# A gathered tile's weighted sum moved from VectorE to TensorE, in a two-sequence encoder layer

### What is the reference?

```python
def chunk(xc):                                   # 128 tokens
    q = (xc @ w_query).reshape(TOK_CHUNK, PEER_HEADS, 2, PEER_HALF)
    s1 = jnp.einsum('thd,hkd->thk', q[:, :, 0], sub_keys_1)
    s2 = jnp.einsum('thd,hkd->thk', q[:, :, 1], sub_keys_2)
    v1, i1 = lax.top_k(s1, PEER_TOPK)
    v2, i2 = lax.top_k(s2, PEER_TOPK)
    ...                                          # top 16 of the 256 sums
    experts = e1 * N_KEYS + e2
    g = jax.nn.softmax(vals, axis=-1)
    u = jnp.take(expert_u, experts, axis=0)
    vv = jnp.take(expert_v, experts, axis=0)
    a = gelu(jnp.einsum('td,thkd->thk', xc, u)) * g
    return jnp.einsum('thk,thkd->td', a, vv)
```

### Which lines change?

Each tile now has its own set of hooks. The first three tiles keep VectorE's sum; the fourth uses the functions that the last four tiles use, on all engines. For that TensorE's program gets hooks in the output projection, the transposes and the routing, and an eighth bank, `bank_g`: the fourth tile is summed in `bank_o` and `bank_g`. ScalarE's extra count on `vdiag_ready` moves ahead of the second `attend`, and the waits on it count from the fourth tile on.

```diff
-    def __init__(self, gather, seq):
-        self.gather, self.seq = gather, seq
+    def __init__(self, gathers, seq):
+        self.gathers, self.seq = gathers, seq
...
-            self.gather[2]((NT * self.seq + tile) * GPT + group, pair, group, k % 2, tile % 2)
+            self.gathers[tile][2]((NT * self.seq + tile) * GPT + group, pair, group, k % 2, tile % 2)
...
-        O = Bank("bank_o")
-        BANKS = [PA, XA, PV, XV, *S, O]
-        SUMS = ((O, PV), (S[0], S[1]))
+        O, G = Bank("bank_o"), Bank("bank_g")
+        BANKS = [PA, XA, PV, XV, *S, O, G]
+        SUMS = ((S[0], S[1]), (O, G))
...
-                    pe.wait_ge(vdiag_ready, (n - NT * GPT) * GS + k + 2)
+                    pe.wait_ge(vdiag_ready, (n - (NT - 1) * GPT) * GS + k + 2)
...
-            gather = (gather_begin, gather_front, gather_back, gather_end)
+            def gather_nothing(*args):
+                pass
+
+            nothing = (gather_nothing,) * 4
+            alone = (gather_begin, gather_front, gather_back, gather_end)
...
-            def attend(s):
+            def attend(s, hooks):
                 nonlocal slab_base
+                hook = Hooks(hooks, s - 1)
...
+                hook.begin(3)
+
                 base = slab_base // 2
                 pe.wait_ge(gated, C * (s + 1))
                 with turns(pe, C // 2, t, {"slab": 2, PV: 2}) as i:
...
                         slabs.up()
+                        hook.back(i, j, 3)
                 slab_base += C
...
                 squares_sum(s, 1)
+                for k in range(C, C + 4):
+                    hook.back(0, k, 3)
                 pe.wait_ge(h_ready, 2 * C * s + 2 * C)
                 for tile in range(NT):
...
                             used[bank].up()
+                    hook.back(0, C + 4 + tile, 3)
                 if s + 1 < SEQS:
                     squares_sum(s + 1, 0)
...
-                with turns(pe, HEADS // 2, t, {"slab": 4, PA: 2, XA: 2, S[0]: 2, S[1]: 2}) as i:
+                for i in rounds(bool(hooks), pe, HEADS // 2, t, {"slab": 4, PA: 2, XA: 2, S[0]: 2, S[1]: 2}):
                     for b in range(2):
                         for j, bank in ((0, PA), (1, XA)):
...
                             slabs.up()
+                            hook.back(i * 2, 16 + 2 * b + j, 3)
...
                 slab_base += 2 * HEADS
+                hook.end(3)
...
-            attend(0)
-            attend(1)
-            gather_alone(pe, gather, t, EVERY_SUM)
+            attend(0, None)
+            attend(1, (nothing, nothing, nothing, alone))
+            gather_alone(pe, alone, t, EVERY_SUM)
...
-            attend(1, beside)
             act.activation(pad_a[:, :], eps[:, :], ACT.Copy).then_inc(vdiag_ready, 1)
+            attend(1, (beside, beside, beside, alone))
             gather_alone(act, alone, t, {})
...
-                dve.wait_ge(vdiag_ready, (n - NT * GPT) * GS + 1)
+                dve.wait_ge(vdiag_ready, (n - (NT - 1) * GPT) * GS + 1)
...
-            attend(1, beside)
+            attend(1, (beside, beside, beside, alone))
```

More of the change, by code:

```diff
@@ L137 @@
 class Hooks:
-    def __init__(self, gather, seq):
-        self.gather, self.seq = gather, seq
+    def __init__(self, gathers, seq):
+        self.gathers, self.seq = gathers, seq
     def begin(self, tile):
-        if self.gather:
+        if self.gathers:
             n = NT * self.seq + tile
-            self.gather[0](n, tile % 2, n // 2 + 1)
+            self.gathers[tile][0](n, tile % 2, n // 2 + 1)
     def front(self, base, k, tile):
-        if self.gather:
+        if self.gathers:
             group = 2 * base + k
             last = isinstance(group, int) and group == GPT - 1
-            self.gather[1]((NT * self.seq + tile) * GPT + group, group, k % 2, tile % 2, last)
+            self.gathers[tile][1]((NT * self.seq + tile) * GPT + group, group, k % 2, tile % 2, last)
     def back(self, base, k, tile):
-        if self.gather:
+        if self.gathers:
             group = 2 * base + k
             pair = (NT * self.seq + tile) * GPT // 2 + base + k // 2
-            self.gather[2]((NT * self.seq + tile) * GPT + group, pair, group, k % 2, tile % 2)
+            self.gathers[tile][2]((NT * self.seq + tile) * GPT + group, pair, group, k % 2, tile % 2)
     def front_on(self, n, tile):
@@ L171, in end @@
     def end(self, tile):
-        if self.gather:
-            self.gather[3](NT * self.seq + tile, self.seq, tile, tile % 2)
+        if self.gathers:
+            self.gathers[tile][3](NT * self.seq + tile, self.seq, tile, tile % 2)
 UNITS = (2 * NT, 2, 2)
```

### What did one profiled run look like?

One profiled execution on the slowest core, in us unless ns is written; L12 is line 12 of the kernel. 1 busy time (PEld: TensorE's weight loads), 2 busy tenths in 40 slices (PEclk: granted clock), 3 DMA queues, 4 the chain that ended last, 5 costly groups with the idle time before them and its releaser, 6 DMA issues.

```text
span 5420.7 us, 40805 instructions
## 1 busy us (share of the span) xinstructions
PE 3655.3 (67%) x10774; PEld 1908.5 (35%) x10774; DVE 3026.7 (56%) x6510; ACT 944.7 (17%) x2120; POOL 2656.0 (49%) x2857
## 2 busy tenths in 40 slices
PE   7999998975465566685548643431676666677667
PEld 2556664432243334453413212110222222222222
DVE  1452113029878887777786787888433444443443
ACT  1232221010022222222201101000111111111111
POOL 0000000000066566776766775433776776776776
PEclk9999998997777776787769876665888888888888
DMA  6111111121177778888878887544998998998998
GB/s 234 61 59 54 52 54 41 57 99 46 63 279 263 274 271 287 312 321 303 305 256 315 297 319 271 192 159 140 349 331 305 340 338 319 344 339 320 336 343 305
DMA packets 349603, 1267.57 MB, mean 234 GB/s; under 512 B 54680, under 2 KB 61240, under 8 KB 340000
## 3 DMA queue, kind: packets, MB, share of 16 engines
q0 software_dynamic: 298016, 1084.36, 55.6%
q1 hardware_dynamic: 49728, 176.50, 9.3%
q10 hardware_dynamic: 1728, 5.24, 0.2%
HBM read 1251.11 MB, written 14.84 MB: 234 GB/s over the span
## 4 chain that ended last, share of the span: by engine, by line
POOL 29%; issue 22%; PE 19%; DVE 18%; DMA 10%; ACT 1%; POOLq 1%; DVEq 0%; SPq 0%; ACTq 0%
POOL vrows L577 13%; POOL urows L565 12%; PE bank_pa L623 7%; PE bank_pv L623 5%; DMA vrows<-in_expert_v,experts_now 5%; DMA urows<-in_expert_u,experts_now 4%; DVE vsum L1296 3%; DVE urows L1257 3%; POOL pad_p L544 3%; POOL experts_now L558 1%; PE bank_xa L623 1%; PE bank_xv L623 1%; DMA w<-in_w_ada 1%; DVE region L1694 1%; DVE region L1698 1%
## 5 line engine op out<-in xcount | busy, mean ns | idle before, releaser
L1257 DVE CUSTOM_DVE_ANT_0 urows<-urows,h_tile 128x1024 f32<-128x1024 f32 x1024 | 1243.9, 1226 | 1112.4 <-DMA urows<-in_expert_u,experts_now 1095.1
L577 POOL DMA_INDIRECT vrows<-in_expert_v,experts_now x1024 | 1209.0, 1181 | 272.2 <-issue 233.7
L565 POOL DMA_INDIRECT urows<-in_expert_u,experts_now x1024 | 1106.3, 1080 | 326.3 <-issue 325.1
L553 POOL DMA_DIRECT2D experts_tile<-experts x8 | 5.1, 642 | 1537.9 <-DMA shares<-share 1537.9
L1296 DVE SCALAR_TENSOR_TENSOR vsum<-vrows,weights,vsum 128x1024 f32<-128x1024 f32 x512 | 658.0, 1285 | 172.6 <-DMA vrows<-in_expert_v,experts_now 159.2
L645 PE MATMUL bank_s<-vrows,vdiag 128*128 128x512 f32 x1024 | 556.9, 706 | 253.7 <-DMA vrows<-in_expert_v,experts_now 253.7
L623 PE MATMUL bank_pa<-hT,w 128*128 128x512 f32 x1152 | 565.4, 648 | 225.0 <-DMA w<-in_w_query 159.1
L645 PE MATMUL bank_o<-vrows,vdiag 128*128 128x512 f32 x512 | 331.7, 736 | 317.1 <-DMA vrows<-in_expert_v,experts_now 316.9
L544 POOL TENSOR_TENSOR pad_p<-zeros 1x1 f32<-1x1 f32 x512 | 208.8, 408 | 595.4 <-DVE dots L1257 563.5
L645 PEld LDWEIGHTS bank_s<-vrows,vdiag 128*128 128x128 f32 x1024 | 226.5, 227 | 584.1 <-issue 420.4
L623 PEld LDWEIGHTS bank_pa<-hT,w 128*128 128x128 f32 x1152 | 237.5, 210 | 534.1 <-issue 455.4
(11 more groups left out here) (239 smaller groups left out, 3862.4 us busy)
## 6 DMA issues: line engine op xcount, KB each, us to landing
w<-in_w_heads SPq DMA_DIRECT2D x40, 1536.0 KB, 9.0
w<-in_w_merge SPq DMA_DIRECT2D x16, 1792.0 KB, 8.4
w<-in_w_ada SPq DMA_DIRECT2D x16, 1536.0 KB, 6.4
w<-in_w_query SPq DMA_DIRECT2D x32, 576.0 KB, 3.9
urows<-in_expert_u,experts_now POOLq DMA_INDIRECT x1024, 5.9
vrows<-in_expert_v,experts_now POOLq DMA_INDIRECT x1024, 6.2
w<-in_w_out SPq DMA_DIRECT2D x16, 512.0 KB, 4.6
region<-bias_rows SPq DMA_DIRECT2D x16, 448.0 KB, 5.8
```

What stands on the lines that cost most here:

```text
L565: pool.indirect_dma_start(out=urows[:, k, :], out_offset=None, in_=ins["expert_u"], in_offset=bass.IndirectOffsetOnAxis(ap=now[:, at, k:k ...
L577: pool.indirect_dma_start(out=vrows[:, h * GS + k, :], out_offset=None, in_=ins["expert_v"], in_offset=bass.IndirectOffsetOnAxis(ap=now[:, ...
L1257: dve.tensor_tensor_reduce(urows[:, k, :], urows[:, k, :], h2_tile[:, b, :], 1.0, 0.0, ALU.mult, ALU.add, dots[:, p, k:k + 1]).then_inc(u_ ...
```

### How long did it take before?

| | |
|---|---|
| time, median of 3 | 5413.68 us (5405.15 to 5423.26) |
| profiled execution | 5422.51 us, its span 5420.7 us |
| VectorE busy | 3026.7 us (56%) |
| TensorE busy | 3655.3 us (67%) |
| GpSimd busy | 2656.0 us (49%) |
| VectorE, TensorE, DMA share in 3100 to 3200 us | 76%, 64%, 95% |
| VectorE, TensorE, DMA share in 3500 to 3600 us | 86%, 40%, 53% |
| output projection's matmuls, 3060 to 3210 us | 128 records of 741 ns in the mean |
| ScalarE's table load ahead of a gelu in the routing | 1283 ns |

### What was predicted before the run?

VectorE binds the second sequence's routing, but was to wait on TensorE's chain: 65 to 80 us more there, 10 to 30 in the projection, a few in the transposes against savings; 5510 us, about 95 slower, range 5455 to 5570.

### What happened to the run time?

New time over old: 1.0078, so slower.

The changed kernel takes 5451.79 us (median of 5, 5443.68 to 5455.30) against 5407.44 us before in the same comparison: ratio 1.0078, 95% interval 1.0060 to 1.0096. It is slower, by 44 us in the medians, less than half of the 95 us forecast and just under the forecast range. The profiled execution's span is 5450.0 us against 5420.7.

A forecast was written before the change was run, and what follows sets the result against it.

The forecast's parts named there:

- The main cause: Routing of the second sequence: products, group sums and scores chain in TensorE's program order, so VectorE waits; 8 to 10 us more a head.
- strongest other way: Routing: sums hide under gathers, each head loses 7 us, time falls to about 5355 us; chance of faster 0.07.
- The routing: Second sequence's routing on the fourth tile: an estimated 63 to 65 us a head, 65 to 80 us more over eight.
- the routing itself: VectorE's part of a head without its two groups: 55.4 − 23.9 = 31.5 us.
- ScalarE's link: Between second product and second group's sums: copy, table load, gelu and new diagonal with VectorE's weights, some 3 us.
- The first sums: First group's sums in a head, 16 matmul records on a TensorE that stood idle: 9.3 us.
- the first scores: Half the scores, at the end of a head's chain after the second group's sums: 2 us.
- The output projection: Stage before the routing: TensorE's added sums there were to cost 10 to 30 us more.
- two sets of 16 records: Output projection: TensorE has two sets in turn for each group, 14 to 18 us.
- The 13 us: Output projection before the change: a group took about 13 us under gathers.
- The norm and the transposes: Stage between projection and routing: transposes wait similarly, a few us, against VectorE's savings there.
- The last four tiles: The part behind the routing: its 1,660 us were to stay as they are.

### Why the prediction had the cause and the direction right and the loss twice too large

The main cause of the 44 us lost is the one that the prediction named. In the routing of the second sequence TensorE runs its program in order: query product, first group's sums, second query product, second group's sums, scores. VectorE needs the scores, and makes the groups' weights only after the head before, so it waits for TensorE's whole string. Its waits went from 5.1 to 19.8 us a head, against 10.3 us of sums that it no longer makes, and a head went from 55.4 to 59.4 us. With the scores put ahead of the same sums a head took 47.4 us and the kernel 5336.15 us, 116 us less than the changed kernel; with the routing's groups alone given back to VectorE it took 5402.13 us, the time of before within the interval. The forecast's strongest other way, that the sums hide and a head loses 7 us, is what the order with the scores first does: 8.0 us less a head than before.

The Trainium skill, "PSUM — Partial Sum Buffer", section "Engine vs sequencer instructions", says that matmuls start and complete in program order; the trace agrees, as the scores began at 3518.08 us, with the last of the second group's sums, though ScalarE had copied the second product out by 3510.04 us.

Two terms of the sum failed; both were too large.

- *The routing, forecast 63 to 65 us a head, 65 to 80 us in all.* Measured 59.4 us, and 36.2 us in all. The forecast took the routing itself, a head without its two groups, as 31.5 us, by subtracting one head's 23.9 us of group work from the mean of six heads. In that same head it had taken 29.9 us (3518.10 to 3548.0), and it is 29.8 us in the first head of both profiles, so the subtraction mixed two heads. The forecast gave ScalarE's link between the second product and the second group's sums 3 us, with a table load; it took 1.7 us (3509.40 to 3511.11), with none. The first sums took 8.6 us for 9.3, the first scores 1.1 for 2. Together this is 4.5 us of a head. The forecast then counted eight heads alike. Six full heads lost 4.0 us each, 24 us; the last lost 12.5, because before it had no further dots to make (45.2 us) and the chain is nearly as long without them (57.7 us). The first lost nothing: its groups stand ahead of its top values, and that stage came out 0.2 us shorter.

- *The output projection, forecast 10 to 30 us.* It cost 0.7 us over seven steps. The forecast set 14 to 18 us for two sets of 16 records against about 13 us for a group before. The 13 us is the number that no row bears out: a step had taken (3194.78 − 3095.82)/7 = 14.1 us. The other came out at its low end: with both sets in its program TensorE was 98.9% busy from 3100 to 3200 us, its granted clock 1.00, and a step took (3181.33 − 3081.68)/7 = 14.2 us. Ahead of the first step 8.2 us were won, where VectorE's four sums had stood (6.0 us with their waits); the forecast did not have this.

The norm and the transposes, forecast at a few us, came to 2.3. The last four tiles, forecast unchanged, show 4.0 us more in this profile; three other kernels with the new banks show 1.5 to 5.0 us more. Why was not tried. Against the middles of the forecast the routing is some 36 us short, and the projection with its first step some 27; that is the miss.

From the end of the third tile on the two profiles differ by 35 us, and the third tile had ended 5.9 us earlier in the profile after, so the spans differ by 29. The medians differ by 44 us, as the profiled execution of before was 15 us above its median. Where those 15 us lie is open; up to the end of the third tile alone the profiles of the five kernels differ by 16 us (3053.4 to 3069.7).

On the table load: the Trainium skill, "ScalarE: Activation LUTs", section "Table sets: the hidden batching unit", says that cheap functions such as copy are in every set, so a copy need not push the gelu's set out. The trace agrees for this link: the copy of 0.60 us at 3509.44 us and the gelu at 3509.93 us stand with no load between them. Elsewhere a load of 1.28 us does stand ahead of such a copy, at 3538.52 us behind an exp, so a copy is not always free of one in this kernel.

### What carries over to other kernels?

When work is moved to another engine, its place in that engine's program decides: put it behind whatever the engine that was relieved waits for, here behind the scores, where the same sums took the kernel from 5451.79 to 5336.15 us. Price a string of dependent work from one turn of one loop, never a mean less a single sample, and price the first and last turns by themselves. Take the price of a stretch that will be full from rows of a full stretch: the projection's records had a mean of 741 ns beside waits, at a granted clock of 0.82, and of 592 ns from 3100 to 3200 us in the changed kernel, at 1.00. And take the time that a stage has now from its own rows: the forecast's 13 us a step were 14.1.

### What was unexpected of the hardware?

TensorE's idle time cost more than itself. Before the second group's sums, idle for 1.71 us in the changed kernel, the first pair of records took 1.12 us and the group 7.0 us, at a granted clock of 1.00 throughout (3511.1 to 3518.0 us). Idle for 4.10 us in the kernel with the second product ahead of both groups' sums, the first three pairs took 2.05, 1.91 and 1.69 us and the group 9.4 us; the granted clock was 0.50 until 3509.9 us and 1.00 from 3511.4 us. On these rows a pair takes 1.0 us at the high of the two clocks (2.4 GHz) and up to twice that at the low one (1.2 GHz). The Trainium skill, "TensorE: Matmul & The Clock Gate", section "Loop structure matters more than you think", says that matmuls behind a long wait for DMA run on the cold clock; these rows agree, as the 4.10 us were a wait for gathered v rows.
